# Seven block products in the first feed-forward, and the second block's modulation on other engines

### What is the reference?

```python
# first block
x = layer_norm(DN_ALPHA * x + mixed, ln1_g[i], ln1_b[i])
h = jnp.square(jax.nn.relu(x @ w_up[i])) @ w_down[i]      # 1024 -> 4096 -> 1024
x = layer_norm(DN_ALPHA * x + h, ln2_g[i], ln2_b[i])
ple = (p[i] @ w_ple[i]) * jax.nn.sigmoid(x @ w_ple_gate[i])
x = layer_norm(DN_ALPHA * x + ple, ln3_g[i], ln3_b[i])

# second block
c_act = jax.nn.silu(c)                                    # 1024 numbers
mod = c_act @ w_ada[l] + b_ada[l]                         # 1024 -> 6 * 1024
sh_m, sc_m, gt_m, sh_f, sc_f, gt_f = jnp.split(mod, 6)
```

### Which lines change?

The class `FeedForward` and its function `feed_forward` are removed, and the first feed-forward is done by `SevenProducts`: 8 full up outputs, 98 up products of 12 matmuls, 98 slices of 12 in the down half, and 16 outputs at the end. The residual rows come back from memory and are scaled in the down half. The product with `w_ada` is cut into 24 units of 256 columns. VectorE does 14 of them in `mix_out_1`, and TensorE turns each there; GpSimd does ten, in halves, in the feed-forward's down half. A barrier and a freeing of semaphores are added ahead of `mix_out_1`, whose second weight chunk is now loaded after that barrier.

```diff
+class Modulation:
+    UNITS, FIRST, BUFS = 24, 14, 7
+    N = 2 * P
...
+    def unit(self, dve, n):
+        w, total = self.buf[self.buf_of(n)], self.sums[:, n % 8, :]
+        dve.wait_ge(self.loaded[self.buf_of(n)], 16 * self.uses(n))
+        if n >= 8:
+            dve.wait_ge(self.turned, n - 7)
+        dve.tensor_scalar(total, w[:, 0, :], self.m.c_act[:, 0:1], None, ALU.mult).then_inc(self.step, 1)
+        for k in range(1, NK):
+            dve.wait_ge(self.step, 7 * n + k)
+            dve.scalar_tensor_tensor(total, w[:, k, :], self.m.c_act[:, k:k + 1], total, op0=ALU.mult,
+                                     op1=ALU.add).then_inc(self.step if k < NK - 1 else self.done, 1)
+
+    def turn(self, pe, n):
+        pe.wait_ge(self.done, n + 1)
+        for t in range(2):
+            mm = pe.matmul(self.m.bank[:, 5, 2 * n + t:2 * n + t + 1], self.sums[:, n % 8, t * P:(t + 1) * P],
+                           self.m.ones[:, 0:1], start=True, stop=True, skip_group_check=True)
+        mm.then_inc(self.turned, 1)
...
+    def half(self, pool, n):
+        u, h = n // 2, n % 2
+        w, total = self.half_buf[h], self.half_sum[:, u % 2, :]
+        pool.wait_ge(self.half_in[h], 16 * (u + 1))
+        c = self.m.c_act[:, 4 * h:4 * h + 4].unsqueeze(2).broadcast_to([P, 4, self.N])
+        pool.tensor_tensor(w, w, c, ALU.mult).then_inc(self.half_step, 1)
+        pool.wait_ge(self.half_step, 5 * u + 2 * h + 1)
+        pool.tensor_tensor(w[:, 0:2], w[:, 0:2], w[:, 2:4], ALU.add).then_inc(self.half_step, 1)
...
 def mix_out_1(nc, m, a, following, F):
...
         def _(sp):
+            for n in range(3, 7):
+                M.load(sp, n)
+            sp.wait_ge(M.done, 3)
+            wt.load(sp, m.wbuf, chunk(a.w_out, 1))
             for i in range(4, NT):
-                sp.dma_start(m.X[:, i, :], a.x0_spill[i]).then_inc(m.x_again, 16)
...
+                sp.dma_start(m.X[:, i, :], a.x0_spill[i]).then_inc(x_upper, 16)
+            for n in range(7, M.FIRST):
+                M.load(sp, n)
...
+            TURN_AFTER = {0: (0,), 1: (1, 2), 2: (3, 4), 3: (5,), 4: (6,), 6: (7, 8), 7: (9,), 8: (10, 11), 9: (12, 13)}
...
+            for n in range(3):
+                M.unit(dve, n)
+            dve.wait_ge(m.x_again, 16 * 4)
+            add(0, 0)
+            M.unit(dve, 3)
...
+            add(7, 0)
+            for n in range(11, M.FIRST):
+                M.unit(dve, n)
...
 def seven_product_feed_forward(nc, m, F, w_up, w_down, following, tail, x_spill, gain_offset=None, ahead=None):
...
+                if F.scaled and 41 <= n < 81 and n % 2:
...
+                    M.load_half(sp, (n - 41) // 2)
...
+            RESIDUAL_AT = (13, 14, 15, 16, 20, 21, 22, 23, 25, 26, 27, 28, 32, 33, 34, 35)
...
+                if F.scaled and n in RESIDUAL_AT:
+                    residual(RESIDUAL_AT.index(n))
...
 def per_layer_embedding
...
-            modulation(0)
+            modulation()
...
-                if q == 5:
-                    modulation(1)
...
 def stages(nc, m, a):
...
+    embed_attention_1(nc, m, a, [chunk(a.w_out, 0)])
+    nc.clear_and_free_semaphores(nc.allocated_since(first))
+    nc.all_engine_barrier()
+    ff_1 = SevenProducts(m, "ffn1", a, (3, 1, 0, 2), "region", True)
+    mix_out_1(nc, m, a, [chunk(a.w_up, c) for c in range(2)], ff_1)
```

More of the change, by code:

```diff
@@ L238, in vector @@
             self.rows(dve, i - 1)
-        if i >= self.LOW_LAG:
+        if i >= self.LOW_LAG and i - self.LOW_LAG not in self.taken_ahead:
             self.low(dve, i - self.LOW_LAG)
@@ L351, in add_product, with __init__, buf_of, uses @@
     return dve.tensor_tensor(x, x, m.bank[:, G % NBANK, :], ALU.add)
+class Modulation:
+    UNITS, FIRST, BUFS = 24, 14, 7
+    N = 2 * P
+    def __init__(self, m, a):
+        self.m = m
+        self.w = a.w_ada_2.rearrange("(k p) (c n) -> c p k n", p=P, n=self.N)
+        self.w_half = a.w_ada_2.rearrange("(h k p) (c n) -> c h p k n", h=2, p=P, n=self.N)
+        slot_0, r3 = m.wbuf[:, 0].rearrange("p k n -> p (k n)"), m.R[3][:].rearrange("p k n -> p (k n)")
+        at = [(m.extra[:], 0), (slot_0, 0), (slot_0, 1)] + [(r3, b) for b in range(4)]
+        self.buf = [t[:, b * 2 * S:(b + 1) * 2 * S].rearrange("p (k n) -> p k n", n=self.N) for t, b in at]
+        self.sums = m.gb[:].rearrange("p a (b n) -> p (a b) n", n=self.N)
+        self.half_buf = [m.extra[:, (2 + b) * S:(3 + b) * S].rearrange("p (k n) -> p k n", n=self.N) for b in range(2)]
+        self.half_sum = m.cst[:, 2:6, :].rearrange("p (a b) n -> p a (b n)", b=2)
+        self.loaded = [m.sem(f"modulation_in_{b}") for b in range(self.BUFS)]
+        self.step, self.done, self.turned, self.taken = (m.sem(f"modulation_{x}") for x in ("step", "done", "turned", "taken"))
+        self.half_in = [m.sem(f"modulation_half_in_{b}") for b in range(2)]
+        self.half_step, self.half_done, self.half_out, self.rows_in = (
+            m.sem(f"modulation_{x}") for x in ("half_step", "half_done", "half_out", "rows_in"))
+        self.spill = a.mod_spill
+        self.rows = m.extra[:, 0:(self.UNITS - self.FIRST) * self.N].rearrange("p (j n) -> p j n", n=self.N)
+    def buf_of(self, n):
+        return n if n < 7 else 3 + (n - 3) % 4
+    def uses(self, n):
+        return 1 if n < 7 else 1 + (n - 3) // 4
+    def load(self, sp, n):
+        if n >= 7:
+            sp.wait_ge(self.done, n - 3)
+        sp.dma_start(self.buf[self.buf_of(n)], self.w[n]).then_inc(self.loaded[self.buf_of(n)], 16)
+    def unit(self, dve, n):
[14 more added lines that the diff above has]
+        mm.then_inc(self.turned, 1)
+    def take(self, dve, bank, c0, c1, at, gain, n):
+        m = self.m
+        dve.tensor_tensor(m.mod[:, c0:c1], m.bank[:, bank, c0:c1], m.cols("b_ada", c0, c1 - c0), ALU.add).then_inc(self.taken, 1)
+        dve.wait_ge(self.taken, n + 1)
+        part = m.mod[:, at:at + 8]
+        m.dve_link(dve, dve.scalar_tensor_tensor(part, part, 1.0, m.cols(gain, 0, 8), op0=ALU.add, op1=ALU.mult))
+    def load_half(self, sp, n):
+        if n >= 2:
+            sp.wait_ge(self.half_done, n - 1)
+        sp.dma_start(self.half_buf[n % 2], self.w_half[self.FIRST + n // 2, n % 2]).then_inc(self.half_in[n % 2], 16)
+    def half(self, pool, n):
[6 more added lines that the diff above has]
+        pool.tensor_tensor(w[:, 0:2], w[:, 0:2], w[:, 2:4], ALU.add).then_inc(self.half_step, 1)
+        pool.wait_ge(self.half_step, 5 * u + 2 * h + 2)
+        if h == 0:
+            if u >= 2:
+                pool.wait_ge(self.half_out, 16 * (u - 1))
+            pool.tensor_tensor(total, w[:, 0], w[:, 1], ALU.add).then_inc(self.half_done, 1)
+        else:
+            pool.tensor_tensor(w[:, 0], w[:, 0], w[:, 1], ALU.add).then_inc(self.half_step, 1)
+            pool.wait_ge(self.half_step, 5 * u + 5)
+            pool.wait_ge(self.half_done, n)
+            pool.tensor_tensor(total, total, w[:, 0], ALU.add).then_inc(self.half_done, 1)
+    def store(self, sp, u):
+        sp.wait_ge(self.half_done, 2 * u + 2)
+        sp.dma_start(self.spill[u], self.half_sum[:, u % 2, :]).then_inc(self.half_out, 16)
+    def load_rows(self, sp):
+        sp.wait_ge(self.half_out, 16 * (self.UNITS - self.FIRST))
+        sp.dma_start(self.rows, self.spill.rearrange("j p n -> p j n")).then_inc(self.rows_in, 16)
@@ L354, in mix_out_1 @@
 def mix_out_1(nc, m, a, following, F):
     wt = m.wt
[L357 to L360, removed]
+    norm = Norm(m, "ln1", LN_EPS, m.cols("ln1_g", 0, 8), m.cols("ln1_b", 0, 8), lambda i: m.R[3][:, :, i * P:(i + 1) * P])
     wt.plan([8, 8])
@@ L366, in mix_out_1 @@
     n0 = wt.used
-    ready = m.sem("mix_out_1_w_split")
+    ready, x_upper = m.sem("mix_out_1_w_split"), m.sem("mix_out_1_x_upper")
+    M = m.modulation
     with nc.Block() as block:
@@ L391, in products @@
                     wt.outs += 1
+                    for n in TURN_AFTER.get(NT * c + g, ()):
+                        M.turn(pe, n)
                 wt.used += 1
@@ L413, in add @@
                                          op1=ALU.add).then_inc(wt.bank_free, 1)
-            for i in range(NT):
-                add(i, 0)
-            for i in range(NT):
+            for n in range(3):
[3 more added lines that the diff above has]
+            M.unit(dve, 3)
+            add(1, 0)
+            M.unit(dve, 4)
+            M.unit(dve, 5)
+            add(2, 0)
+            M.unit(dve, 6)
+            split()
+            add(3, 0)
+            dve.wait_ge(x_upper, 16 * 4)
+            add(4, 0)
+            M.unit(dve, 7)
+            add(5, 0)
+            M.unit(dve, 8)
+            M.unit(dve, 9)
+            add(6, 0)
+            M.unit(dve, 10)
+            add(7, 0)
+            for n in range(11, M.FIRST):
+                M.unit(dve, n)
+            norm.taken_ahead = (3,)
+            for i in range(NT):
+                if i == 4:
+                    dve.wait_ge(M.turned, M.FIRST)
+                    M.take(dve, 5, 0, 2 * M.FIRST, 8, "g_pre_mix", 0)
```

(148 more changed lines are left out.)

260 lines of the change are left out of this document (36 added, 224 removed).

### What does the profiler show before the change?

One profiled execution on the slowest core, in us unless ns is written; L12 is line 12 of the kernel. 1 busy time (PEld: TensorE's weight loads), 2 busy tenths in 40 slices (PEclk: granted clock), 3 DMA queues, 4 the chain that ended last, 5 costly groups with the idle time before them and its releaser, 6 DMA issues. The chain is left out here.

```text
span 3735.1 us, 42816 instructions
## 1 busy us (share of the span) xinstructions
PE 3520.9 (94%) x16875; PEld 2797.5 (75%) x16875; DVE 2355.9 (63%) x3274; ACT 1145.7 (31%) x2244; POOL 391.6 (10%) x174
## 2 busy tenths in 40 slices
PE   7997898999999989997699999999999999989989
PEld 6664676888888768876677888887777777777687
DVE  7677377555556673999858776768323334446493
ACT  1566230000001352124344224444112223332461
POOL 0113014222331001133100000000000000000000
PEclk9997899999999899999899999999999999999999
DMA  4100212222222121110013436533111221242221
GB/s 168 35 23 23 79 56 84 83 97 109 86 83 99 69 85 54 46 57 23 18 72 125 161 137 216 175 109 145 58 53 60 83 76 59 82 164 97 72 66 76
DMA packets 170935, 323.52 MB, mean 87 GB/s; under 512 B 14992, under 2 KB 45829, under 8 KB 170757
## 3 DMA queue, kind: packets, MB, share of 16 engines
q1 hardware_dynamic: 170756, 321.09, 24.4%
HBM read 248.18 MB, written 72.88 MB: 86 GB/s over the span
## 5 line engine op out<-in xcount | busy, mean ns | idle before, releaser
L130 PE MATMUL banks<-region_parts 128*128 128x512 f32 x2986 | 1195.6, 400 | 40.0 <-DVE region L635 7.5
L132 PE MATMUL banks<-region_parts,weight_chunks_parts 128*128 128x512 f32 x1888 | 739.0, 391 | 0.0
L131 PE MATMUL banks<-region_parts 128*128 128x512 f32 x1802 | 703.8, 391 | 0.0
L130 PEld LDWEIGHTS banks<-region_parts 128*128 128x128 f32 x2986 | 566.8, 190 | 168.3 <-issue 17.9
L132 PE MATMUL banks<-region_parts 128*128 128x512 f32 x1632 | 641.0, 393 | 0.0
L131 PE MATMUL banks<-weight_chunks_parts,region_parts 128*128 128x512 f32 x1536 | 604.7, 394 | 0.0
L132 PEld LDWEIGHTS banks<-region_parts,weight_chunks_parts 128*128 128x128 f32 x1888 | 356.0, 189 | 76.0
L131 PEld LDWEIGHTS banks<-region_parts 128*128 128x128 f32 x1802 | 340.1, 189 | 69.8 <-issue 2.2
L132 PEld LDWEIGHTS banks<-region_parts 128*128 128x128 f32 x1632 | 309.9, 190 | 66.0
L131 PEld LDWEIGHTS banks<-weight_chunks_parts,region_parts 128*128 128x128 f32 x1536 | 293.1, 191 | 63.0 <-issue 4.1
L124 DVE TENSOR_TENSOR region_parts<-region,region_parts 128x512 fp32r<-128x512 f32 (+2 forms) x249 | 266.6, 1072 | 42.1 <-ACT region_parts L848 25.3
(11 more groups left out here) (432 smaller groups left out, 5205.3 us busy)
## 6 DMA issues: line engine op xcount, KB each, us to landing
weight_chunks<-in_w_in SPq DMA_DIRECT2D x19, 2048.0 KB, 8.4
weight_chunks<-in_w_up SPq DMA_DIRECT2D x16, 2048.0 KB, 9.3
region<-left_spill SPq DMA_DIRECT2D x98, 256.0 KB, 2.6
extra<-in_w_ada SPq DMA_DIRECT2D x16, 1536.0 KB, 10.8
weight_chunks<-in_w_down SPq DMA_DIRECT2D x9, 2048.0 KB, 7.7
x_spill<-region SPq DMA_DIRECT2D x32, 512.0 KB, 2.6
weight_chunks<-in_w_out SPq DMA_DIRECT2D x8, 2048.0 KB, 8.0
region<-x_spill SPq DMA_DIRECT2D x32, 512.0 KB, 6.2
```

The costliest lines, as they stand in the source:

```text
L130: pe.matmul(out, m.parts(lhs[0]), m.parts(rhs[0]), start=first, stop=False, skip_group_check=shared)
L131: pe.matmul(out, m.parts(lhs[0]), m.parts(rhs[1]), start=False, stop=False, skip_group_check=shared)
L132: return pe.matmul(out, m.parts(lhs[1]), m.parts(rhs[0]), start=False, stop=last, skip_group_check=shared)
```

### How fast was the old version?

| what | us |
|---|---|
| median of three runs | 3739.97 (3738.09 to 3740.79) |
| the profiled execution | 3736.94 |
| its span | 3735.1 |
| TensorE busy | 3520.9 (94%) |
| VectorE busy | 2355.9 (63%) |
| ScalarE busy | 1145.7 (31%) |
| GpSimd busy | 391.6 (10%) |

### What happened to the run time?

Faster: a run takes 1.8% less time than it did.

The kernel after takes 3670.89 us (3669.38 to 3672.21) against 3739.97 us: a ratio of 0.9821, 95% interval 0.9808 to 0.9833, or 69 us less.

A forecast was written before the change was run, and what follows sets the result against it. The prediction took TensorE, busy 94% of the span, to bound the kernel around the change. Its sum was 3740 - 100 + 17 + 4 + 30 + 4 = 3695 us, with 3662 to 3718 in 8 of 10.

The forecast's parts named there:

- the number of products: First feed-forward: matmuls of 512 columns fall from 3072 to 2736, all on the path, saving 336 x 0.227 = 76 us.
- A stall of TensorE at 560 to 580 us: First feed-forward, kernel before: 11 us idle and some 4 us at lowered granted clock were to go.
- VectorE and GpSimd were to take turns: Down half: GpSimd products and VectorE's SBUF operations alternate, adding 30 us over twenty halves.
- the twenty half units: Down half: each takes some 7.5 us against TensorE's 5.44, 40 us in all before the deduction.
- VectorE's lead: Down half: VectorE runs ahead by 11 us, taken off the 40 us to leave 30.
- The 4.1 us of GpSimd in a half unit: Down half: GpSimd's time per half unit, scaled by columns from 5.47 us for a 3072-column product.
- VectorE's units of the modulation: First mixer: fourteen units of eight dependent 256-column operations make TensorE fall behind by about 17 us.
- 49 us of units against 43 us of TensorE: First mixer: fourteen units at an estimated 3.5 us each, set against TensorE's time in that half.
- An extra barrier: First mixer: the added barrier costs 4 us.
- Loads and residual rows in the feed-forward: First feed-forward: loads and residual rows add 4 us.
- Small modulation products and a wait in the per-layer embedding: Per-layer embedding: these were to go, saving about 9 us.
- The feared way to a slower kernel: Turns cost 90 us instead of 30, the mixer loses 50 for want of weights: about 3790 us; slower 0.02.

### Why was the prediction right, and where its sum was off?

The main cause is the number of products. The first feed-forward now needs 2736 matmuls of 512 columns instead of 3072, and outside its stalls TensorE is busy without a gap: with the 336 removed products computed once more in the up half, the kernel took 3748.98 us instead of 3670.89, 78.1 us more, 0.232 us a product, and slower than before the change. The forecast had priced this at 76 us, 0.227 us a product. The kernel took 3670.89 us against a forecast of 3695 (3662 to 3718): the direction and the largest terms held, and the sum was 24 us too high.

Point by point:

- *A stall of TensorE at 560 to 580 us of the kernel before was to go, 15 us.* Right, by the two traces; no run takes it out alone. TensorE waited 13.0 us there for VectorE, and products at a granted clock of 0.86, 0.67 and 0.79 in three windows cost some 4 more. VectorE was late because its operations on the residual rows, 1.22 us alone, took 2.7 to 5.7 us beside GpSimd's, and a low part, else 0.69 us, took 5.7. In the kernel after these waits are gone. The stage from its first output to its last is 60.0 us shorter; with 76 us of products saved and 34 us of a new stall, 18 us are left for the old one.
- *VectorE and GpSimd were to take turns in the down half, 30 us.* The mechanism was right, the size a little low. Between 923 and 1065 us 122 VectorE operations took 146.3 us; with GpSimd's operations cut to one column, and its loads kept, the same 122 took 85.3 us, TensorE's waits for them fell from 21.3 to 0.9 us, and the kernel took 3636.63 us: the turns cost 34 us. A subtraction of 512 columns with both inputs in SBUF took 2.38 us beside a GpSimd product that held 2.34 us, and 0.68 us with GpSimd cut; an addition from PSUM stayed at 0.68 us. The Trainium skill, page "SBUF — State Buffer", section "Who interferes with whom", says that a VectorE instruction with two SBUF inputs and a GpSimd instruction that reads SBUF shut each other out for a whole instruction; the trace agrees, 2.38 us beside GpSimd against 0.68 us. That 30 came so near 34 is in part luck. The forecast had 7.5 us for each of the twenty half units, 40 us more than TensorE's products, and took off 11 us for VectorE's lead. The half units passed in 140.3 us, 7.0 us each, and with GpSimd cut in 107.6: a difference of 32.7 us, less than 40, and nothing to be seen of the 11. The 4.1 us of GpSimd in a half unit, said to be scaled by columns, are not that either: 1792 or 2048 columns, at the 5.47 us that it gives for 3072, come to 3.2 to 3.6.
- *VectorE's units of the modulation were to make TensorE fall behind in the first mixer, 17 us.* Too high, and the cause was half wrong. The stage grew by 11.1 us. With the units cut to their first step it still took 6.7 us longer than before, while VectorE waited for TensorE at all additions but one: those 6.7 us are TensorE's turning products of one column, 56 records of about 0.12 us, which the forecast gave no price. VectorE's fourteen units, 55 us, cost 4.4 us. The forecast's 49 us of units against 43 us of TensorE give 6 us and not 17; about 17 comes out only with VectorE's additions, 0.69 us each, and its 6.7 us for splitting a weight chunk, which the forecast does not name. And TensorE's part was too short: the last units are turned behind the tenth output, not the eighth, so 54 us of its products pass meanwhile, and the turning products as well.
- *An extra barrier, 4 us.* The mixer's first product came 1.3 us later, so it costs no more than that.
- *Loads and residual rows in the feed-forward, 4 us.* Nothing seen. From 590 to 930 us, where the residual rows are scaled, every window of 10 us in the trace has TensorE busy in full, and with GpSimd's operations cut 0.9 us of waits for VectorE's low parts remain after that.
- *Small modulation products and a wait in the per-layer embedding were to go, 9 us.* Right in size: 3.8 us from a first set of 30 products that are now 20, 60 records of one column that are now 40, and 7.3 us from the second set of 18, which is gone; 11 us. The second set's 36 records took 4.3 us in the kernel before, and from 1290 to 1300 us, behind them, the granted clock was 0.66, which cost some 3 more. The wait of 1.2 us ahead of the first set is in both traces.
- *What was not in the sum.* First, the second block's feed-forward uses the class that the change reorders. In the kernel before VectorE waited 7.44 us there for the stores of the first squares, which stood behind a 2 MB load, and TensorE 5.8 us behind VectorE. That reordering alone, put into the kernel before, gave a ratio of 0.9979 (0.9969 to 0.9989), 8 us, with an interval of 4 to 12. Second, the seam of mixer and feed-forward: one low part that the first up product needs is now taken an addition earlier, TensorE no longer waits 3.5 us for it (in the kernel before, until its first up product at 506.67 us, not at about 511), and the granted clock in the two windows from 500 to 520 us is 1.00 where it was 0.79 and 0.87; 5.6 us. This second point is read from the two traces alone.

By stages: +1 for the barrier, +11 for the mixer, -6 for the seam, -76 for the products, -18 for the old stall, +34 for the turns, -11 for the per-layer embedding and -7 for the second feed-forward are -72 us. The parts for products, old stall and turns hang together: the 18 are what the other two leave, and half of the saved products were in the down half, where some would have hidden in the new stall. Some 4 us are lost again in the third block, whose code did not change. All five other traces are 4 to 8 us longer there than the one of the kernel before, even that with the reordering in the second feed-forward alone, which has nothing else of the change. In that one and in the kernel after the largest step lies where the kernel before has a granted clock of 1.00, from 3520 to 3530 us: with the reordering alone it is 0.69 there, and 0.83 at the same place of the kernel after. Why it was lower stays open. What made the forecast too high is thus above all its list: it priced only the stages that the change names. It also gave the mixer 6 us too much, the barrier 3 and the loads 4.

The feared way to a slower kernel, turns of 90 us and a mixer short of weights by 50, did not come. The turns made VectorE's 122 operations 61 us longer, and 34 of that reached the end; with GpSimd cut, VectorE is busy for 185 of the 230 us from 870 to 1100, so it had time to give. The weights passed at 317 to 378 GB/s from 410 to 440 us in the mixer with its units cut, with TensorE busy all the while.

### What carries over to other kernels?

Where TensorE was busy without a gap, 336 products more cost 78.1 us, their full time, and everything else in such a change is a question of which stage has slack for the work that moves. GpSimd was not a free engine here beside a VectorE some 80% busy, with two SBUF inputs in 99 of its 122 operations. For a stage like this, add per step GpSimd's time and that of VectorE's operations with two SBUF inputs, and compare the sum with TensorE's: the forecast's 7.5 us and the 7.0 us measured both stand above 5.44. Whether GpSimd's work does better beside stretches where VectorE reads PSUM or rests was not tried (in the up half 23% of VectorE was free from 700 to 800 us). When a change touches a shared class, price every stage that uses the class, not only the one that it names.

### What did the runs show of the hardware?

A product of one column was not free on TensorE: 56 records of them, each with a 128x128 weight load, lengthened the mixer by 6.7 us, some 0.12 us a record, half of what a product of 512 columns took there. And a GpSimd operation of 256 columns took 1.05 to 1.13 us in 28 of 30 cases when it alternated with VectorE, where one of 1024 columns took 2.34 in the middle of twenty: work cut small for GpSimd cost more per column, turns included, and each piece was one more turn for VectorE to wait out. With one column, most operations still took 0.2 to 0.5 us.
